# Attention heads stacked in pairs on 128 partitions, and one weight chunk's low part per pass made on GpSimd

**Profile.** How to read it: one execution, slowest core, us unless ns; L and a number is a source line. 1 busy time by engine, 2 the same in 40 slices (tenths; PEclk the granted TensorE clock), 3 DMA queues, 4 the chain that set the end, 5 groups by cost and what they waited for, 6 DMA issues and landing times.

```text
span 1457.6 us, 24445 instructions
## 1 busy us (share of the span) xinstructions
PE 1441.8 (99%) x8561; PEld 1257.9 (86%) x8561; DVE 1145.0 (79%) x1831; ACT 766.8 (53%) x1253; POOL 143.6 (10%) x140
## 2 busy tenths in 40 slices
PE   8999999999999999999999999999999999999999
PEld 7888889888888888889988888888887899888887
DVE  5777777878787777777787787878899977577776
ACT  6343476663434543437656434478598665453432
POOL 0000015100000000002420000020433310000000
PEclk9999999999999999999999999999999999999999
DMA  8666555446656666565545656656422256546662
GB/s 321 194 200 200 195 165 176 163 149 193 201 190 199 209 201 201 195 193 168 166 159 181 203 188 201 195 182 210 151 87 83 85 179 189 175 160 197 196 200 84
DMA packets 71360, 261.74 MB, mean 180 GB/s; under 512 B 8048, under 2 KB 8048, under 8 KB 71024
## 3 DMA queue, kind: packets, MB, share of 16 engines
q1 hardware_dynamic: 69984, 253.79, 54.0%
q10 hardware_dynamic: 1296, 6.85, 1.3%
HBM read 259.56 MB, written 1.05 MB: 179 GB/s over the span
## 4 chain that ended last, share of the span: by engine, by line
PE 92%; DVE 4%; ACT 2%; issue 1%; POOL 0%; DMA 0%; ACTq 0%; DVEq 0%
PE work L773 25%; PE work L774 12%; PE acc L486 9%; PE acc L487 9%; PE acc L488 9%; PE work L486 8%; PE work L487 7%; PE work L488 7%; DVE wlo L472 1%; PE work L1509 1%; PE acc L1538 1%; ACT whi L465 1%; PE acc L1574 1%; PE work L1510 0%; PE work L678 0%
## 5 line engine op out<-in xcount | busy, mean ns | idle before, releaser
L472 DVE TENSOR_TENSOR wlo<-raw,whi 128x1024 fp32r<-128x1024 f32 (+1 forms) x460 | 549.9, 1222 | 174.8 <-ACT whi L465 173.4
L773 PE MATMUL work<-xboth,whi 128*128 128x512 f32 x1600 | 552.3, 391 | 0.0
L465 ACT ACTIVATE whi<-raw 128x1024 fp32r<-128x1024 f32 x480 | 475.2, 1039 | 59.6 <-PE work L488 33.5
L774 PE MATMUL work<-xboth,wlo 128*128 128x256 f32 x1600 | 442.2, 276 | 0.0
L773 PEld LDWEIGHTS work<-xboth,whi 128*128 128x128 f32 x1600 | 300.3, 188 | 64.3
L774 PEld LDWEIGHTS work<-xboth,wlo 128*128 128x128 f32 x1600 | 300.4, 188 | 3.7
L851 ACT ACTIVATE sg<-sg 128x256 f32<-128x256 f32 x100 | 41.8, 418 | 464.2 <-DVE sg L892 464.2
L486 PE MATMUL acc<-whi,hhi 128*128 128x512 f32 x440 | 173.2, 394 | 0.0
L487 PE MATMUL acc<-wlo,hhi 128*128 128x512 f32 x440 | 172.1, 391 | 0.0
L488 PE MATMUL acc<-whi,hlo 128*128 128x512 f32 x440 | 171.8, 390 | 0.0
L486 PE MATMUL work<-xboth,whi 128*128 128x256 f32 (+1 forms) x424 | 121.1, 286 | 0.0
(11 more groups left out here) (441 smaller groups left out, 2172.2 us busy)
## 6 DMA issues: line engine op xcount, KB each, us to landing
raw<-stream SPq DMA_DIRECT2D x480, 512.0 KB, 3.7
par<-pm ACTq DMA_DIRECT2D x2, 1644.5 KB, 7.1
pfa<-pf_a ACTq DMA_DIRECT2D x3, 516.0 KB, 4.7
pfb<-pf_b ACTq DMA_DIRECT2D x2, 516.0 KB, 8.1
x<-x_in SPq DMA_DIRECT2D x2, 512.0 KB, 5.8
out<-x SPq DMA_DIRECT2D x4, 256.0 KB, 2.0
par<-pm ACTq DMA_DIRECT2D x1, 820.0 KB, 4.2
pre<-pf_a ACTq DMA_DIRECT2D x1, 4.0 KB, 3.9
```

What stands on the lines that cost most here:

```text
L465: nc.scalar.activation(chunk(whi, place, c)[:, cols], chunk(raw, place, c)[:, cols], ACT.Copy).then_inc(hi_ready, 1)
L472: nc.vector.tensor_tensor(chunk(wlo, place, c)[:, cols], chunk(raw, place, c)[:, cols], chunk(whi, place, c)[:, cols].bitcast(F32), ALU.su ...
L773: nc.tensor.matmul(o[:, :], hi[:, k * P:(k + 1) * P], xboth[:, k, :], start=k == 0, stop=False)
L774: m = nc.tensor.matmul(o[:, 0:S], lo[:, k * P:(k + 1) * P], xhi[:, k, :], start=False, stop=k == KD - 1)
```

**Old kernel.**

| what | value |
|---|---|
| median of three runs | 1461.91 us (1459.5 to 1462.04) |
| the profiled execution | 1459.69 us, its span 1457.6 us |
| TensorE matmul busy | 1441.8 us, 99% of the span |
| VectorE busy | 1145.0 us, 79% |
| ScalarE busy | 766.8 us, 53% |
| GpSimd busy | 143.6 us, 10% |
| chain that ended last | PE 92%, DVE 4%, ACT 2% |
| VectorE's low part of a chunk (L472) | 460, mean 1222 ns |
| GpSimd's rotations (L1918, L1919) | means of 1288 to 1413 ns each |
| compressed scores (L1497), matmul | 32 records, 3.7 us busy |
| VectorE waiting for ScalarE's high part before L472 | 173.4 us |

**Reference program.**

```python
q = rms_norm_2(heads(q, N_HEADS), q_norm_g).reshape(bsz, seq, N_KV_HEADS, GQA, HEAD_DIM)
kc = rms_norm_2(compress(k_cmp, 0), k_norm_g[0])
s = jnp.einsum('bqhgd,bchd->bhgqc', q, kc) * scale        # compressed keys: 8 blocks of 32 tokens
p_cmp = masked_softmax(s, cmp_end[None, :] <= pos[:, None])
...
o = g[..., 0:1] * o_cmp + g[..., 1:2] * unchunk(o_sel) + g[..., 2:3] * unchunk(o_win)
return o.reshape(bsz, seq, ATTN_WIDTH) @ w_o
```

**Modification.** Two heads, one of each key head, now lie above each other on the 128 partitions of `qT`. In `kT` and `kcT` the rows of the other key head are zeros, so that one matmul over 128 rows still gives one head's scores. Each pass has one score matmul over selected and window keys together and one mask matmul. The heads are reordered in the weights ahead of the launch. `xchi` and `xclo` have places of their own, and the last chunk in each pass's list of low parts goes to GpSimd, right behind its rotations.

```diff
-        qT = m1("qT", [HD, 8, S])
-        kT = m1("kT", [HD, 4, S])
+        qT = m1("qT", [P, PAIRS, S])
+        kT = m1("kT", [P, 2, 2, S])
...
-                for b in range(2):
-                    name = f"qt{t}{b}"
-                    begin2(pe, name)
-                    for a in range(4):
-                        h = 4 * b + a
-                        m = nc.tensor.transpose(bank2(name, slice(a * P, (a + 1) * P))[0:HD], xn[:, t, h * HD:(h + 1) * HD], ident[:, :])
-                    done(name, m)
+                name = f"qt{t}"
+                begin2(pe, name)
+                for a in range(PAIRS):
+                    m = nc.tensor.transpose(bank2(name, slice(a * P, (a + 1) * P)), xn[:, t, a * P:(a + 1) * P], ident[:, :])
+                done(name, m)
...
-                for a in range(4):
-                    m = nc.tensor.transpose(bank2(name, slice(a * P, (a + 1) * P))[0:HD], xn[:, t, 512 + a * HD:512 + (a + 1) * HD], ident[:, :])
+                for a in range(2):
+                    m = nc.tensor.transpose(bank2(name, slice(a * P, (a + 1) * P)), xn[:, t, 512 + a * P:512 + (a + 1) * P], ident[:, :])
...
-                for h in range(8):
-                    m = nc.tensor.matmul(bank2(f"cs{t}", slice(h * 8, h * 8 + 8)), qT[:, h, t * P:(t + 1) * P], kcT[:, (h // 4) * 8:(h // 4) * 8 + 8], start=True, stop=True)
+                for a in range(PAIRS):
+                    m = nc.tensor.matmul(bank2(f"cs{t}", slice(a * 16, a * 16 + 16)), qT[:, a, t * P:(t + 1) * P], kcT[:, :], start=True, stop=True)
                 done(f"cs{t}", m)
-            channel(7)
+                if t == 0:
+                    channel(7)
...
-                for b in range(2):
-                    nc.tensor.matmul(bank2(f"sc{r}", slice(b * S, b * S + nkeys(t))), qT[:, h, t * P:(t + 1) * P], kT[:, 2 * b + h // 4, 0:nkeys(t)], start=True, stop=False)
-                    m = nc.tensor.matmul(bank2(f"sc{r}", slice(b * S + t * P, b * S + (t + 1) * P)), identr[:, :], maskr[:, :], start=False, stop=True)
-                done(f"sc{r}", m)
+                both = bank2(f"sc{r}").rearrange("p (b n) -> p b n", b=2)
+                nc.tensor.matmul(both[:, :, 0:nkeys(t)], qT[:, h // 2, t * P:(t + 1) * P], kT[:, h % 2, :, 0:nkeys(t)], start=True, stop=False)
+                done(f"sc{r}", nc.tensor.matmul(both[:, :, t * P:(t + 1) * P], identr[:, :], maskr[:, :].unsqueeze(1).broadcast_to([P, 2, P]), start=False, stop=True))
...
             job2.wait(act, JOB2["kct"])
-            copy("kct", kcT[:, :], bank2("kct", slice(0, 16))[0:HD])
+            for g in range(2):
+                rows, blocks = slice(g * HD, (g + 1) * HD), slice(g * 8, (g + 1) * 8)
+                ins = nc.scalar.activation(kcT[rows, blocks], bank2("kct", blocks)[rows], ACT.Copy)
+            emptied("kct", ins)
...
                 rot_ready.inc(tt(rotated[:, r % 2, 0, :, :], g2[:, :, :], cosr, ALU.mult))
+                split_lo_pool(pool, place, SPLIT_AFTER[r][-1:])
...
-            kcn_ready.inc(stt(out=kcn[0:16, :], in0=kcn[0:16, :], scalar=kc_st[0:16, 1:2], in1=par[0:16, PN["k_g"]][:, 0:HD], op0=ALU.mult, op1=ALU.mult))
+            step(stt(out=kcn[0:16, 1, :], in0=kcn[0:16, 0, :], scalar=kc_st[0:16, 1:2], in1=par[0:16, PN["k_g"]][:, 0:HD], op0=ALU.mult, op1=ALU.mult))
+            kcn_ready.inc(nc.vector.tensor_copy(kcn[0:16, 0, :], kcn[0:16, 1, :]))
...
-                split_lo(dve, place, SPLIT_AFTER[r])
+                if SPLIT_AFTER[r][:-1]:
+                    dve.wait_ge(lo_ready, place.count(SPLIT_AFTER[r][0] - 1))
+                    split_lo(dve, place, SPLIT_AFTER[r][:-1])
```

More of the change, by code:

```diff
@@ L44 @@
 MIX2_CHUNKS = 90
+PAIRS = 4
+HEAD_ORDER = [4 * (i % 2) + i // 2 for i in range(2 * PAIRS)]
 HELD = 4
@@ L167 @@
 BANKED2 = (["q0", "q1"] + [f"kvc{i}" for i in range(4)] + ["ng", "u0", "ngt", "u1", "u2", "kv0", "kv1", "u3", "hid0", "cv0", "cv1", "hid1", "cv2",
-           "cv3", "hidt0", "hidt1", "cv4", "cmp0", "cmp1", "cv5", "qt00", "qt01", "qt10", "qt11", "kt0", "kt1", "cv6", "kct", "cs0", "cs1", "cv7"])
+           "cv3", "hidt0", "hidt1", "cv4", "cmp0", "cmp1", "cv5", "qt0", "qt1", "kt0", "kt1", "cv6", "kct", "cs0", "cv7", "cs1"])
 _turns = [name for name in BANKED2 if name not in CHANNELS]
@@ L291, in block_program @@
         scope = ExitStack()
-        qT = m1("qT", [HD, 8, S])
-        kT = m1("kT", [HD, 4, S])
-        blocks_scope = ExitStack()
-        xchi, xclo = [blocks_scope.enter_context(nc.sbuf_tensor(name, [P, 2, 16, 16], F32R)) for name in ("xchi", "xclo")]
-        blocks_scope.close()
+        qT = m1("qT", [P, PAIRS, S])
+        kT = m1("kT", [P, 2, 2, S])
+        xchi, xclo = m1("xchi", [P, 2, 16, 16], F32R), m1("xclo", [P, 2, 16, 16], F32R)
         otok = m1("otok", [P, T, 512])
         hidT = m1("hidT", [P, 2, 16])
-        kcn = m1("kcn", [16, HD])
-        kcT = m1("kcT", [HD, 16])
+        kcn = m1("kcn", [16, 2, HD])
+        kcT = m1("kcT", [P, 16])
         zpad = m1("zpad", [P, S + 2])
@@ L1491, in mix2_pe @@
             kcn_ready.wait(pe, 1)
-            done("kct", nc.tensor.transpose(bank2("kct", slice(0, 16))[0:HD], kcn[0:16, :], ident[0:16, 0:16]))
+            done("kct", nc.tensor.transpose(bank2("kct", slice(0, 16)), kcn[0:16].rearrange("p a n -> p (a n)"), ident[0:16, 0:16]))
             evac2.wait(pe, BY_ACT2.index("kct") + 1)
@@ L1573, in values @@
                     for k in range(t + 1):
-                        m = nc.tensor.matmul(acc[:, 0, at:at + HD], pT[:, r % 2, (b * 2 + k) * P:(b * 2 + k + 1) * P], xn[:, k, 768 + b * P + (h // 4) * HD:768 + b * P + (h // 4 + 1) * HD],
+                        m = nc.tensor.matmul(acc[:, 0, at:at + HD], pT[:, r % 2, (b * 2 + k) * P:(b * 2 + k + 1) * P], xn[:, k, 768 + b * P + (h % 2) * HD:768 + b * P + (h % 2 + 1) * HD],
                                              start=k == 0, stop=k == t)
@@ L1717, in mix2_act @@
             inputs(1)
-            act.wait_ge(consts2, 8)
+            act.wait_ge(consts2, 10)
             turns(0)
@@ L1780, in mix2_act @@
             job2.wait(act, JOB2["cmp0"])
-            copy("cmp0", kcn[0:16, :], bank2("cmp0", slice(0, HD))[0:16])
+            copy("cmp0", kcn[0:16, 0, :], bank2("cmp0", slice(0, HD))[0:16])
             ahead(5)
             for t in range(T):
-                for b in range(2):
-                    job2.wait(act, JOB2[f"qt{t}{b}"])
-                    copy(f"qt{t}{b}", qT[:, 4 * b:4 * b + 4, t * P:(t + 1) * P], bank2(f"qt{t}{b}")[0:HD].rearrange("p (a n) -> p a n", a=4))
+                job2.wait(act, JOB2[f"qt{t}"])
+                copy(f"qt{t}", qT[:, :, t * P:(t + 1) * P], bank2(f"qt{t}").rearrange("p (a n) -> p a n", a=PAIRS))
             for t in range(T):
                 job2.wait(act, JOB2[f"kt{t}"])
-                copy(f"kt{t}", kT[:, :, t * P:(t + 1) * P], bank2(f"kt{t}")[0:HD].rearrange("p (a n) -> p a n", a=4))
+                turned = bank2(f"kt{t}", slice(0, S)).rearrange("p (b n) -> p b n", b=2)
+                for g in range(2):
+                    rows = slice(g * HD, (g + 1) * HD)
+                    ins = nc.scalar.activation(kT[rows, g, :, t * P:(t + 1) * P], turned[rows], ACT.Copy)
+                emptied(f"kt{t}", ins)
             conv(6)
             job2.wait(act, JOB2["kct"])
-            copy("kct", kcT[:, :], bank2("kct", slice(0, 16))[0:HD])
+            for g in range(2):
+                rows, blocks = slice(g * HD, (g + 1) * HD), slice(g * 8, (g + 1) * 8)
+                ins = nc.scalar.activation(kcT[rows, blocks], bank2("kct", blocks)[rows], ACT.Copy)
+            emptied("kct", ins)
             split_hi(act, place, [D_CONV[6] + 6])
@@ L1879, in mix2_act, with mix2_pool @@
             split_hi(act, place, range(D_PAD + 6, MIX2_CHUNKS + 2))
-        def mix2_pool(pool):
+        def mix2_pool(pool, place):
             def mean_pow(out_, in_, n):
@@ L1999, in mix2_dve @@
                 xc32.inc(tt(xc[:, w], xc[:, w], bc(par[:, PN["pe"]][:, w * 16:(w + 1) * 16], 16), ALU.add))
-            dve.wait_ge(consts2, 8)
+            dve.wait_ge(consts2, 10)
             fraction(0)
@@ L2055, in mix2_dve @@
             evac2.wait(dve, BY_ACT2.index("cmp0") + 1)
-            step(tt(sq[0:16, 0, 0:HD], kcn[0:16, :], kcn[0:16, :], ALU.mult))
+            step(tt(sq[0:16, 0, 0:HD], kcn[0:16, 0, :], kcn[0:16, 0, :], ALU.mult))
             step(nc.vector.tensor_reduce(kc_st[0:16, 0:1], sq[0:16, 0, 0:HD], AX.X, ALU.add))
@@ L2085, in mix2_dve @@
                 step(tt(cst[:, 0:8], cst[:, 0:8], ngate[:, t * 24:(t + 1) * 24].rearrange("p (h n) -> p h n", n=3)[:, :, 0], ALU.mult))
-                step(tt(pc[:, t, 0:4, 0:8], c3[:, 0:4, :], bc(cst[:, 0:4], 8), ALU.mult))
-                pc_ready.inc(tt(pc[:, t, 4:8, 8:16], c3[:, 4:8, :], bc(cst[:, 4:8], 8), ALU.mult))
+                for g in range(2):
+                    ins = tt(pc[:, t, g::2, g * 8:(g + 1) * 8], c3[:, g::2, :], bc(cst[:, g:8:2], 8), ALU.mult)
+                    if g == 0:
```

(12 more changed lines are left out.)

**Predicted.** TensorE was taken to set the pace in the passes, VectorE close behind. From 1461.9 us, less 8.7 (TensorE's work) and 2.5 (VectorE's relief), plus 0.5 (longer chain), came 1451.2; predicted 1451.5 us, range 1446.5 to 1457 us.

**Effect.** Slower: a run takes 1.1% more time than it did.

The changed kernel took 1477.23 us (median of 4 runs, 1476.37 to 1478.76) against 1461.97 us (median of 4 runs of the kernel before, 1459.5 to 1462.32): a ratio of 1.0112 with a 95% interval of 1.01 to 1.0123. It is slower by 15.3 us, and its profiled span is 1474.8 us against 1457.6.

The account below looks back on a forecast made before the run.

Parts of the forecast that it names:

- VectorE loses a subtraction of 1.2 us per pass, so it ceases to be close to the limit: In the sixteen passes: VectorE, relieved by the low part's move to GpSimd, removes part of the stalls and low clock, 2.5 us.
- room for 5.0 us in a pass of about 7: GpSimd per pass: low part about 2.4 us plus two rotations some 2.6 us, 5.0 us in about 7, which fits.
- the smaller work of TensorE: Score products and masks 5.6 us, compressed scores 1.8 us, twelve fewer transposes perhaps 1.3 us: together 8.7 us saved.
- the longer chain: Ahead of the compressed keys: one VectorE copy and one more ScalarE copy take back 0.5 us.
- the relief of VectorE: In the passes: one subtraction fewer on VectorE removes part of the stalls and of the low clock, 2.5 us.
- In the sixteen passes TensorE sets the pace: In the passes: TensorE works nearly throughout and bounds the time, VectorE close behind, busy 9.7 and 9.1 of 10 us.
- one wide score product and one wide mask matmul: Each pass's score work: odd pass from 1.76 to 1.41 us, even from 1.34 to 0.99, 5.6 us in sixteen.
- the product over 512 columns: Odd pass's score work: one product should take 1.04 us, followed by one mask of about 0.37 us.
- The scores against the compressed keys: Compressed scores, 3.7 us of TensorE in the table: halving their matmuls saves 1.8 us.
- The twelve transposes fewer: TensorE's transposes: twelve fewer give perhaps 1.3 us.
- The way to the other side: GpSimd's subtraction waits for ScalarE's high part, delaying rotations: 0.7 us a pass, 11 us, about 1467 us; slower 0.03.

**Why the prediction was wrong.**

The prediction was 1451.5 us, faster (its own sum gave 1451.2), and the kernel took 1477.23 us, slower by 15.3 us.

**Main cause.** Moving the low part of one weight chunk per pass to GpSimd stopped VectorE for longer than it relieved it. While GpSimd subtracts (2.5 us, reading SBUF), a VectorE operation with two operands in SBUF stands still until it is done: sums of 0.42 us took 2.6 us. In the passes four lines of VectorE's work took 33.0 us more, 31.0 of it beside these subtractions, and the subtractions that left VectorE saved 19.5 us. Four more kernels show that it is this and not something beside it. With the low parts moved and the heads left as they were, the kernel took 1477.66 us against 1460.31, a ratio of 1.0113, nearly the 1.0112 of the whole change. With GpSimd's subtraction replaced by memsets of the same length, behind the same waits, it took 1450.62 us. With all low parts on VectorE and useless subtractions on GpSimd that no other engine waits for, it took 1479.72 us. And with the stacked heads alone it took 1459.57 us.

**The step that failed: "VectorE loses a subtraction of 1.2 us per pass, so it ceases to be close to the limit".** The prediction asked whether GpSimd had room for 5.0 us in a pass of about 7, which was right (GpSimd was busy for 76.3 us of 125), and took VectorE to be relieved by its own time for the subtraction. It did not ask what VectorE can't do while GpSimd works. In the passes VectorE became busier by 14.7 us. The trace before held the sign of it. The operation on `frac` there, with its count, and its shortest, median and longest time in ns:

```profile
L1938 DVE SCALAR_TENSOR_TENSOR frac<-tokens_f,s5p,frac x16: 477/486/1348, 990.4 to 1140.5; 128x256 f32<-128x256 f32 x16
```

The long ones began beside GpSimd's rotations of 1.3 us, and so did a product of 128 x 8 numbers that took 1044 ns in the mean. A subtraction of 2.5 us is a longer hold of the same kind.

That the kernel with memsets took 1450.62 us, close to the forecast, does not make the rest of the sum right. The prediction had put 8.7 us on the smaller work of TensorE, less 0.5 for the longer chain, and 2.5 us on the relief of VectorE. Stacked heads alone brought 0.7 us, and the relief without the hold, on top of them, another 9.0 us. The total is near and its parts are not, so the nearness is luck.

**"In the sixteen passes TensorE sets the pace", and the 8.7 us counted from it.** This step failed as well. The stacked heads alone cut TensorE's busy time in the passes by 8.9 us and the kernel by at most 0.16% (ratio 0.9993, interval 0.9984 to 1.0003). TensorE and VectorE were nearly level: of 113 us before TensorE was busy for 111.4 and VectorE for 106.7; with the stacked heads alone it was 102.5 and 108.4 of 112, and much of the chain went over to VectorE. The saving on TensorE paid only together with a relief of VectorE, and in the changed kernel there was none. What such a relief is worth without the stacked heads was not run.

**The terms of the 8.7 us.** In each pass one wide score product and one wide mask matmul took the place of two of each, which was to save 0.35 us a pass, 5.6 us in all. In passes at the full granted clock it saved 0.6 us (1.67 to 1.08 us and 1.25 to 0.61 us), and over the sixteen 7.5 us in the changed kernel and 8.5 us with the stacked heads alone. The direction was right, the sizes were not: in the odd pass the mask began 0.56 us behind the product over 512 columns, where 1.04 us had been worked out, and the next matmul 0.52 us behind the mask, where 0.37 us had been put without a row. The scores against the compressed keys fell from 3.7 to 2.9 us, not by 1.8, but their first half ran at 0.50 of the clock in the changed kernel. The twelve transposes fewer, put at 1.3 us without a row, saved 1.2 (2.9 to 1.7 us).

**The chain to the compressed keys.** One more copy on VectorE and one more on ScalarE were put at 0.5 us. GpSimd's first rotation of the passes came 2.2 us later, with the stacked heads alone as with the whole change, while TensorE's first score matmul of the passes came only 0.4 us later (1047.68 against 1047.25). The key's transpose came 1.0 us later (1039.59 against 1038.59), behind VectorE's added copy, which took 1.05 us for 16 x 64 numbers. The second group of compressed scores now lies behind a weight chunk, and VectorE waited 2.0 us for compressed scores, where it had not before. How the 2.2 us divide between the two was not tried.

**The way to the other side.** The prediction named a way to be slower: GpSimd waits for ScalarE's high part, the rotations come late, about 1467 us (its own terms, 11 and 2.5 us on top of 1451.2, give 1465). GpSimd waited 0.9 us in all for the high part ahead of its subtractions and 8.8 us for VectorE's low part, and with these waits left in place beside memsets the kernel was faster than before. The direction had the right engine and the wrong reason.

Behind the passes the kernel lost another 2.8 us. A group of eight records of the attention's values started 3.8 us after the last pass's first rotation (1183.85 against 1180.04) and 1.0 us after it before (1166.62 against 1165.65): TensorE left the passes further behind. That it does so because it had waited for late exponentials (3.6 us at 1177.73) is read from the trace, not tested.

**What to carry to other kernels.**

An engine that is nearly idle is not free for its neighbour's work: before moving an elementwise operation with SBUF inputs from VectorE to GpSimd, count the VectorE operations on two SBUF operands that will lie beside it, and price each at what is left of GpSimd's operation. One long operation on GpSimd is worse than it looks, because a VectorE operation with two SBUF operands that starts inside it ends behind it; an operation with its second operand in PSUM went on undisturbed here. Where two engines are both busy nearly all the time, relieving one alone can leave the time where it is, as with TensorE here. And look in the trace for the same line at two durations: it shows the hold before the change makes it dear.

**What the runs showed of the hardware that was not expected.**

The hold works both ways. In the last pass of the changed kernel GpSimd's rotation took 2.18 us in place of 1.28, and VectorE's own low part had started 0.16 us ahead of it. Timeline:

```profile
1179.88 1.20 DVE L472 TENSOR_TENSOR wlo<-raw,whi 128x1024 fp32r<-128x1024 f32 x1
...
1180.04 2.18 POOL L1922 TENSOR_TENSOR rotated<-g,par 128x512 f32<-128x512 f32 x1 [4.51 <-DVE g L2158]
...
1182.17 1.28 POOL L1923 TENSOR_TENSOR rotated<-g,par 128x512 f32<-128x512 f32 x1
```

The kernel before shows the same in its last pass, with two low parts on VectorE in a row:

```profile
1165.49 3.42 DVE L472 TENSOR_TENSOR wlo<-raw,whi 128x1024 fp32r<-128x1024 f32 x2
...
1165.65 2.17 POOL L1918 TENSOR_TENSOR rotated<-g,par 128x512 f32<-128x512 f32 x1 [5.98 <-DVE g L2148]
```

The first low part holds the rotation, and the rotation then holds the second low part, which took 2.30 us in place of 1.22.

Small operations are held like large ones: the product of 128 x 8 numbers took 1044 ns in the mean beside a rotation (170 ns at 1170.37 in the trace before, with none running), and the added copy of 16 x 64 numbers took 1.05 us beside GpSimd's work on 128 x 512. The Trainium skill's rule in the page "SBUF — State Buffer", section "Who interferes with whom", that `copy` and `tensor_scalar` can contend with GpSimd as well where they run in a mode that uses both ports, fits this copy and one more case: with unread subtractions added to GpSimd, a clamp of `frac` (one SBUF operand and two constants) took 1.39 us in place of 0.43. The modes themselves can't be read from these traces. Such an operation and a memset can hold each other too: with memsets in place of GpSimd's subtraction the clamp took 0.85 us at 1120.74, beside a memset begun at 1120.37, and the memset that began inside the clamp took 1.11 us in place of 0.95.
